# Retention gate tiles as raw fp32 strips with the decode row folded, and a reordering around seven waits

**Trace summary.** One profiled execution on the slowest core, in us unless ns is written; L12 is line 12 of the kernel. 1 busy time (PEld: TensorE's weight loads), 2 busy tenths in 40 slices (PEclk: granted clock), 3 DMA queues, 4 the chain that ended last, 5 costly groups with the idle time before them and its releaser, 6 DMA issues.

```text
span 376.0 us, 7560 instructions; the slowest of 8 cores (369.7 to 376.0 us)
## 1 busy us (share of the span) xinstructions
PE 351.3 (93%) x3060; PEld 266.1 (71%) x3060; DVE 267.8 (71%) x480; ACT 138.4 (37%) x312; POOL 39.3 (10%) x54
## 2 busy tenths in 40 slices
PE   0899997899999799999999989999999999999995
PEld 0799994468889668888888788566766655555553
DVE  3750999977956574779788887757220799999966
ACT  2659369275156766434344332030110221111100
POOL 0001246423024140000000000000000000000000
PEclk9999999899999989999999998999899999999999
DMA  7999656239009999579643629269386999999901
GB/s 193 334 334 331 225 178 183 102 103 282 24 4 293 296 293 335 143 235 320 238 145 115 222 85 282 82 207 312 154 292 207 329 349 329 348 340 341 356 27 29
DMA packets 15347, 84.59 MB, mean 225 GB/s; under 512 B 3118, under 2 KB 3792, under 8 KB 7120
## 3 DMA queue, kind: packets, MB, share of 16 engines
q1 hardware_dynamic: 14160, 79.39, 64.5%
q0 software_dynamic: 1152, 4.72, 4.0%
HBM read 83.15 MB, written 0.95 MB: 224 GB/s over the span
## 4 chain that ended last, share of the span: by engine, by line
PE 69%; DVE 14%; DMA 8%; ACT 4%; issue 3%; SPq 1%; DVEq 0%; ACTq 0%
PE pair L504 24%; DMA x_tok<-in_x_tok 6%; PE pair L513 5%; PE pair L476 4%; PE pair L477 4%; PE pair L478 4%; PE pair L604 3%; PE pair L837 3%; PE pair L650 2%; PE pair L817 2%; DMA ring_raw<-in_w_rg 2%; DVE ring_lo L220 2%; DVE fold L1531 2%; PE pair L725 2%; ACT square_junk L1051 2%
## 5 line engine op out<-in xcount | busy, mean ns | idle before, releaser
L220 DVE TENSOR_TENSOR ring_lo<-ring_raw,ring_hi 128x2048 fp32r<-128x2048 f32 (+2 forms) x17 | 34.2, 2013 | 19.9 <-ACT ring_hi L215 19.9
L476 PE MATMUL pair<-wq_hi,page_t_hi 128*128 128x260 f32 x128 | 38.7, 302 | 0.0
L477 PE MATMUL pair<-wq_hi,page_t_lo 128*128 128x260 f32 x128 | 36.2, 283 | 0.0
L478 PE MATMUL pair<-wq_lo,page_t_hi 128*128 128x260 f32 x128 | 36.2, 283 | 0.0
L1245 ACT ACTIVATE k_squares<-pair 128x512 f32<-128x512 f32 x32 | 19.2, 599 | 44.0 <-PE pair L478 42.8
L215 ACT ACTIVATE ring_hi<-ring_raw 128x2048 fp32r<-128x2048 f32 (+2 forms) x17 | 28.6, 1683 | 14.9 <-PE pair L563 5.3
L1589 DVE TENSOR_REDUCE page_ssq<-k_squares 128x8 f32<-128x512 f32 x32 | 21.7, 681 | 9.4 <-ACT k_squares L1245 9.2
L1531 DVE SCALAR_TENSOR_TENSOR fold<-ring_raw,padded,fold 128x512 f32<-128x512 f32 x31 | 23.3, 751 | 5.3 <-ACT padded L1309 3.8
L476 PEld LDWEIGHTS pair<-wq_hi,page_t_hi 128*128 128x128 f32 x128 | 24.1, 188 | 3.4 <-issue 1.5
L477 PEld LDWEIGHTS pair<-wq_hi,page_t_lo 128*128 128x128 f32 x128 | 24.1, 189 | 0.1
L478 PEld LDWEIGHTS pair<-wq_lo,page_t_hi 128*128 128x128 f32 x128 | 24.1, 188 | 0.0
(11 more groups left out here) (393 smaller groups left out, 882.5 us busy)
## 6 DMA issues: line engine op xcount, KB each, us to landing
ring_raw<-in_w_up SPq DMA_DIRECT2D x6, 1024.0 KB, 10.9
ring_late<-in_w_down SPq DMA_DIRECT2D x5, 1024.0 KB, 17.8
ring_raw<-in_w_down SPq DMA_DIRECT2D x5, 1024.0 KB, 20.3
ring_raw<-in_w_rv SPq DMA_DIRECT2D x4, 1024.0 KB, 7.3
ring_raw<-in_w_rg SPq DMA_DIRECT2D x4, 1024.0 KB, 7.8
ring_raw<-in_w_gr SPq DMA_DIRECT2D x4, 1024.0 KB, 7.5
ring_late<-in_w_up SPq DMA_DIRECT2D x4, 1024.0 KB, 8.7
ring_mid<-in_w_gm SPq DMA_DIRECT2D x3, 1024.0 KB, 13.3
```

Of the source, the lines that this page charges most:

```text
L220: self.nc.vector.tensor_tensor(self.low_of(g)[:, 0:k * c], self.raw_of(g)[:, 0:k * c], self.high[g % self.HI][:, 0:k * c].bitcast(F32), AL ...
L476: mm(out, xh, wh, start=(n == 0), stop=False, skip_group_check=True)
L477: mm(out, xl, wh, start=False, stop=False, skip_group_check=True)
L478: last = mm(out, xh, wl, start=False, stop=(n == len(pairs_of) - 1), skip_group_check=True)
```

**Old kernel.**

| what | us |
|---|---|
| median of 3 executions | 376.99 (376.72 to 379.27) |
| profiled execution, device time | 377.82 |
| its span on the slowest core (core 3) | 376.0 |
| spans of the 8 cores | 369.7 to 376.0 |
| PE busy | 351.3 (93%) |
| DVE busy | 267.8 (71%) |
| ACT busy | 138.4 (37%) |
| POOL busy | 39.3 (10%) |

**Computes.**

```python
xn = rms_norm(h, lp['norm_mix'])
rq, rk, rv, rg, qa, ckv, kr, gr, gm = split_cols(xn @ lp['w_in'])
# retention over rq, rk, rv (4 heads, state 128 x 256) gives o_ret
# latent attention over the prompt, or over the 32 pages of the sequence, gives o_mla

def finish_layer(h, o_ret, rg, o_mla, gr, gm, lp):
    o_ret = rms_norm(o_ret).reshape(B, T, RET_V_W)
    r = (jax.nn.silu(rg) * o_ret) @ lp['w_ret_o']
    m = o_mla.reshape(B, T, MLA_V_W) @ lp['w_mla_o']
    mixed = jax.nn.sigmoid(gr) * r + jax.nn.sigmoid(gm) * m
    h = h + mixed @ lp['w_out']
    u = jax.nn.relu(rms_norm(h, lp['norm_ffn']) @ lp['w_up'])
    return h + (u * u) @ lp['w_down']
```

**Modification.**

**Gate tiles.** The four retention gate tiles take the second way: raw strips on PE, and four folds of DVE per tile. `SPLIT` moves from the first `gr` tile to the first `rg` tile, which takes their four splits from ACT and DVE, and the tiles behind move through the ring's buffers, `gr` 0 to 2 into three middle buffers that no tile held before. A new `gate_row` sums the folded decode row into the same bank, ACT's sigmoid and DVE's silu product (`gate_in`) are cut into the strips and four pieces for the decode row. Own rows of x (`own_x`) are fetched and scaled earlier.

**Order.** The first tile is split in halves behind the first half of x; the query transposes stand behind the second key tile; DVE's splits of `x_tok` and of tiles are mixed with its key reductions; the states use two banks; the stack splits move into the first gate step; the pages per gate are cut by a table; the retention rows (`ret_row`) are taken out of `ret_out` and put ahead of three waits; the last MLP tile has two of its four row steps on PE.

```diff
-    SPLIT = FIRST["gr"]
+    SPLIT = FIRST["rg"]
-        seven, most = [4, 5, 6, 1, 2, 3, 0], [7, 8, 9, 10, 11, 12, 2, 3, 0, 4, 5, 6, 1]
+        seven, most = [4, 5, 6, 1, 2, 3, 0], [7, 8, 9, 10, 11, 12, 5, 6, 1, 2, 3, 0, 4]
...
+    state_bank = lambda h: bank(2 if h % 2 else 7)
+    CUT = (0, 2, 5, 7, 10, 13, 16, 18, 21, 23, 26, 29, NPG)
...
@@ tensor
         for t, (t0, n) in enumerate(TILES):
+            if t == 2:
+                turn_queries()
...
         def new_state(h):
             pe.wait_ge(o_out, h + 1)
             pe.wait_ge(kd_out, NT + 1)
-            wait(pe, sn_ready, h)
-            mm(bank(7)[:, (h % 2) * DV:(h % 2 + 1) * DV], k_new[:, h, :], o_tok[:, h, :], start=True, stop=True, skip_group_check=True).then_inc(sn_done, 1)
+            if h == 1:
+                pe.wait_ge(ab_out, 4)
+            wait(pe, sn_ready, h - 1)
+            mm(state_bank(h)[:, 0:DV], k_new[:, h, :], o_tok[:, h, :], start=True, stop=True, skip_group_check=True).then_inc(sn_done, 1)
...
-                    pe.wait_ge(sig_done, 2 * c - 2)
-            if c < 2:
-                tile(G["rg"] + n, bank(4)[0:OWN, :], *own(4 * half), half == 0, half == 1)
-            else:
-                pe.wait_ge(own_set, 3)
-                strips(G["rg"] + n, bank(4)[:, 0:256], lambda k: own_x[:, 4 * half + k, 0:NEW], half == 0, half == 1).then_inc(ring.used, 1)
+                    pe.wait_ge(sig_done, 2 * c)
+            pe.wait_ge(own_set, 3)
+            strips(G["rg"] + n, bank(4)[:, 0:256], lambda k: own_x[:, 4 * half + k, 0:NEW], half == 0, half == 1).then_inc(ring.used, 1)
+
+        def gate_row(c):
+
+            pe.wait_ge(ring.folded, ring.folds(G["rg"] + 2 * c + 1))
+            for i in range(4):
+                last = mm(bank(4)[32 * i:32 * i + 32, 256:256 + P], ones[:, 0:32], acc_a[c % 2][:, P * i:P * i + P], start=True, stop=True, skip_group_check=True)
+            last.then_inc(dsum, 1)
...
@@ vector
+        def gate_in(c):
+
+            dve.wait_ge(sig_done, 2 * c + 2)
+            for h in range(2):
+                strip = slice(NEW * h, NEW * h + NEW)
+                V.scalar_tensor_tensor(silu[0:NEW, 512 * c + 256 * h:512 * c + 256 * h + 256], bank(4)[strip, 0:256], r_strip[strip, 0:1], sig[strip, 3, :], ALU.mult, ALU.mult)
+            for i in range(4):
+                row = slice(32 * i, 32 * i + 2)
+                last = V.scalar_tensor_tensor(silu[NEW:OWN, 512 * c + P * i:512 * c + P * i + P], bank(4)[row, 256:256 + P], r_strip[row, 1:2], sig[row, 2, 0:P], ALU.mult, ALU.mult)
+            last.then_inc(silu_done, 1)
...
@@ SOFT
+        ret_row(3)
         pe.wait_ge(uv_in, 64)
         pe.wait_ge(lat_new, 2)
```

More of the change, by code:

```diff
@@ L452, in program @@
     WORK, MOST = [], 24
+    CUT = (0, 2, 5, 7, 10, 13, 16, 18, 21, 23, 26, 29, NPG)
     for n in range(12):
         WORK.append(("gate", n))
-        for page in range(NPG * n // 12, NPG * (n + 1) // 12):
+        for page in range(CUT[n], CUT[n + 1]):
             WORK.append(("page", page))
+            if n % 2 and page == (NPG - 1 if n == 11 else CUT[n] + 1):
+                WORK.append(("sums", n // 2))
             if page % GP == GP - 1:
@@ L784, in tensor @@
                 turn(bank(7)[:, HK:HK + P], page_keys(n), ident).then_inc(krp_turned, 1)
+            elif what == "sums" and n < 2:
+                gate_row(n)
             elif what == "sums":
@@ L861, in tensor @@
                 rope(n)
+            elif what == "ret_row":
+                ret_row(n)
             elif what == "ret":
@@ L1217, in page_hi @@
             copy(ct_hi[n % CT_PARTS][:], page_t(n)).then_inc(ct_hi_done, 1)
-        def gate(n):
-            g = G["rg"] + n
-            if n in (1, 3):
-                c = n // 2
-                act.wait_ge(ring.used, g + 1)
-                nc.scalar.activation(silu[:, c * 512:(c + 1) * 512], bank(4)[0:OWN, :], ACT.Sigmoid, scale=r_tok[0:OWN, 0:1]).then_inc(sig_done, 1)
         def gate_out(c):
-            act.wait_ge(dsum, SUMS["gate"] + c - 1)
+            act.wait_ge(dsum, SUMS["gate"] + c + 1)
             act.wait_ge(r_more, 7)
+            if c < 2:
+                wait(act, silu_done, c)
+                nc.scalar.activation(sig[:, 3, :], bank(4)[:, 0:256], ACT.Sigmoid, scale=r_strip[:, 0:1]).then_inc(sig_done, 1)
+                nc.scalar.activation(sig[:, 2, 0:P], bank(4)[:, 256:256 + P], ACT.Sigmoid, scale=r_strip[:, 1:2]).then_inc(sig_done, 1)
+                return
             nc.scalar.activation(sig[:, c - 2, :], bank(4)[:, 0:256], ACT.Sigmoid, scale=r_strip[:, 0:1]).then_inc(sig_done, 1)
@@ L1556, in gate @@
                 rsqrt(dve, y_o[0:OWN], t_o[0:OWN], ss_o[0:OWN], chain, N_CHAIN["o"], roots)
[L1557 to L1563 removed]
+            c, half = divmod(n, 2)
+            dve.wait_ge(own_set, 3)
+            fold(g, acc_a[c % 2], lambda k: own_x[:, 4 * half + k, NEW:NEW + 1], half == 0, SUMS["gate"] + c - 1)
             if 4 <= n < 4 + RH:
@@ L1591, in vector @@
                     page_lo(n + AHEAD)
-            elif what == "turn":
-                if n == 0:
-                    L(G["rg"] + 3)
+            elif what == "sums" and n < 2:
+                gate_in(n)
             elif what == "rope":
```

140 lines of the change are left out of this document (69 added, 71 removed).

**After the run.** Faster: a run takes 1.3% less time than it did.

The changed kernel takes **373.2 us** (median of 4 executions, 372.8 to 373.6) beside 378.1 for the kernel before (4 executions, 376.7 to 379.3). The ratio is 0.987, with a 95% interval of 0.983 to 0.992: some 4.9 us faster. The forecast was 369.6 with a range of 364 to 376. Its gain of 7.4 us was 2.5 too large; the time lies 3.6 above the forecast, as the median of before is also 1.1 higher here than the 376.99 it started from. Every median here is over executions in the faster of two states; in the other, some of the cores show a mean clock of 0.93 or less over their span.

The account below looks back on a forecast made before the run. PE was taken as the bound, busy 351.3 of 376.0 us. Terms -1.95 - 2.73 + 2.5 - 1.0 - 0.8 - 3.4 = -7.4 from 377.8 gave 370.4, less 0.8 to the median: 369.6 us, range 364 to 376.

Parts of the forecast that it names:

- The query transposes: Before the key tiles: transposes after two key tiles let the key tiles start earlier, a gain of 1.95 us.
- The state product: Ahead of the state product: two banks, early own_x and no gate tile splits on DVE remove a 2.73 us wait.
- rival 4: The first gate tile or own_x lands late and PE still waits at 129; 372.3 us, chance 0.06.
- The four gate tiles: First to fifth gate tile: fp32 strips make DVE the bound; fifth tile 2.5 us later, PE idle 5.4 in four pieces.
- rivals 1 and 3: Gate tiles: DVE keeps up, 364.2 us, chance 0.12; or DVE does not catch up, idle pieces recur behind, 375.0, chance 0.10.
- the ledger: DVE's listed work before it may release the fifth gate tile's bank: 30.2 us, so that tile starts 32.8 us in.
- a step inside the stretch that DVE bounds is largely covered: Gate tiles: a fall of the clock there costs little, up to PE's 5.4 us of idle time.
- The two prices of rules: fp32 gate tile: estimate 3.41 us, the row's 1.95 used; gate_in: 2.2 us by rows, 1.8 by formula.
- Rows ahead of waits and the last fold: Retention rows fill waits of 0.61 and 0.39, gain 1.0 us; one fold less at the kernel's end, gain 0.8.
- The clock: Falls from 2.4 to 1.2 GHz after idle pieces, 1.7 us each; slowest core's four become two uncovered, 3.4 us less.
- Rival 2: Four uncovered clock steps stay on the slowest core because there are more short waits; 373.0 us, chance 0.11.
- Rival 5: Slower: the clock stays at 1.2 GHz through the gate tiles; 391.6 us, chance 0.06.

Follow-up runs that it names:

- experiment 11: The changed kernel with the query transposes put back ahead of the key tiles; 375.6 us, ratio 0.993 to the kernel before.
- experiment 7: The changed kernel with the states in one bank again, each state product waiting for the update of the head ahead; ratio 0.984 to the kernel before.
- experiment 1: The changed kernel with the four retention gate tiles back to three products with splits, all reordering kept; 371.3 us, ratio 0.977.
- experiment 4: The changed kernel with retention rows 0 and 3 back behind their waits and one row step of the last tile on PE; 374.2 us, ratio 0.985.
- experiment 10: The changed kernel with ACT emptying the gates' bank, plus the first two gate_row steps one page later and other page cuts; 371.2 us, ratio 0.982.
- experiment 3: The changed kernel with the order of the start undone, first tile fetched and split ahead of the first part of x; 372.3 us, ratio 0.981.
- experiments 6: The changed kernel with gate_in's four decode row pieces replaced by one fill with zeros, decode row of the retention output left out; 369.4 us, ratio 0.978.
- experiment 9: The changed kernel with ACT copying raw strips and row out of the gates' bank, so PE waits for ACT instead of DVE; 369.7 us, ratio 0.977.

**Why the prediction came out as it did.**

Point by point, by its own steps.

*The query transposes:* 1.95 forecast, 1.5 measured by experiment 11 without clock. The order works as said; the 0.82 us of "issue" ahead of the first key tile, which no step had, is more than the difference.

*The state product:* 2.73 forecast; 2.3 on the clear cores (10.56 to 8.22), 3.3 on the slowest. Right in size. Of its two reasons the forecast needed only one: without the splits the wait is gone with one bank too (experiment 7), and with the splits it is gone with two banks and the new order (experiment 1). The first gate tile is not late, so rival 4 didn't happen.

*The four gate tiles:* +2.5 forecast; +3.5 measured on the clear core, +6.5 on the slowest. **This is the step that failed, as a term that was mis-sized.** Its mechanism is right: DVE becomes the bound, PE shows four waits, on the engines and at the places named, and they end with the fifth tile, so that rivals 1 and 3 didn't happen. Three sizes are wrong.

First, the ledger is too short. It puts the fifth tile 32.2 us behind the first (32.8 less the 0.6 ahead of it); the clear core has 34.4. The folds begin 6.0 us behind the first tile's start instead of 4.6, since the low parts of two pages stand ahead of them and wait for ACT, and ACT for PE: 1.4. `gate_in` takes 0.97 + 1.44 = 2.4 each instead of 2.2: 0.5 in all. DVE waits 0.39 + 0.35 for squares: 0.7. These come to 2.6; the whole that was missing is 2.2, so the other operations were put some 0.4 too long.

Second, the stretch before was taken 1.7 us shorter than it is, for the low clock at 129. But core 5 before, the only one with its clock at 1.00 there, needed 31.3 from the first to the fifth tile, and core 3 with the low clock 30.8. Core 5 has a wait instead, where the others have next to none:

```profile
PE pair L725 <- DVE page_t_lo L1535: 1.8, 1, 1.8
```

PE was hidden behind DVE's low parts of pages there already, and that step was free. These two errors point opposite ways. From the first tile to the fifth the forecast comes to 32.2 - (30.27 - 1.19) = 3.1 us more than before (1.19 is PE's way from 132.12 to the first tile at 133.31), and 3.5 were measured on the clear core: that this is close is luck.

Third, "a step inside the stretch that DVE bounds is largely covered" holds only for a short one. Where the low clock lasts 3.4 us, PE's wait ahead of the third tile takes it up: on core 2 of experiment 7 it shrinks from 1.84 to 0.51, and the stretch is 34.39 as without a step. Where it lasts 6.8 us, as on core 5 of the changed kernel, the wait gives only 0.6 (1.20 is left), and the stretch is 1.9 us longer. For while PE is slow, the pages that DVE works on come late and DVE starves with it: on core 5 it waits 2.33 us for a page's squares in place of 0.39. On the slowest core DVE is busy 30.1 of 37.3 us, on the clear one 30.0 of 34.4: the same work, with more idle time. A bound that lives on what PE delivers covers a slow PE only as far as PE had a wait to give.

The two prices of rules, beside their rows. All four tiles last 1.95 us where the clock held. The Trainium skill (FP8 and Floating Point Precision, TensorE Precision Notes) speaks of four passes for true fp32, from which the estimate of 3.41 was made; the trace does not agree with that estimate, and the row was the right choice. A piece of `gate_in` with 2 x 128 numbers takes 1.44 / 4 = 0.36 us, one of 64 x 256 takes 0.485. The Trainium skill (VectorE: DVE Perf Modes, the section on the TRN2 errata) has a fixed latency for each operation; the direction agrees, but the estimate of 1.8 us for `gate_in` from its formula is further off than the rows' 2.2.

*Rows ahead of waits and the last fold:* 1.0 + 0.8 forecast, 1.8 measured by experiment 4. Right. Some 0.4 more went between the last page and the value product, and 0.84 between the fifth tile and the last page, where no cost had been written down. There the forecast had overlooked the two waits of PE of 1.0 and 0.7 us at L784 and L504. No run here undoes what removed them; the table of pages per gate is a candidate, since experiment 10, which changes it again, has 0.55 us at a gate tile for ACT's `sig_new` on all eight cores.

*The start:* nothing forecast, nothing measured (experiment 3).

*The clock:* four steps on the slowest core before, two uncovered ones forecast, 3.4 us less. After, that core has one low stretch, and it costs some 2.0 of the 2.9 by which its gate stretch is longer than the clear one's; 0.85 is the "issue" gap. Beside core 1, core 3 lost 1.6, 1.0, 1.6 and 1.6 us before in the stages that hold its four steps, 5.7 in all, so that some 3.7 went. That is close, but the places differ. The forecast left the one around 222 and part of the one around 64; both are gone on all eight cores, the one around 222 with the wait at L784. What is left stands behind the gate stage's new waits, on cores 1, 2, 3 and 5.

So without the clock the forecast's terms sum to -4.0, and by the experiments and the clear cores they come to -1.5 - 2.3 + 3.5 - 1.8 - 1.2 = -3.3: 0.7 of the 2.8 us by which 377.8 - 7.4 missed 373.2. The rest is the core. Core 2 comes to its first product at 12.11, core 3 did at 10.97: 1.1 us. It needs 0.3 more up to the first state product, and it has the gap of 0.85 in the gate stretch. With the 0.7 that makes 3.0, and the clock gave 0.3 more than forecast: 2.7 of the 2.8. As long as some cores lose 5 us to their clock, they are the slowest whenever they started. With one low stretch left, the core that is slowest is one that also started late. The sum was made for core 3 and took over its early start.

Rival 2 (four steps stay, 373.0) meets the time but not the reason: no such four steps are there. Rival 5 took the gate stretch at the low clock throughout; core 2 has it for some 7 us.

**What to carry to other kernels.**

An engine that is busy for 71% of the whole can be full in the one stage where its work lies: make the ledger for the stage, count what its first instruction waits for, and take its lag for cover only as far as the covered engine has a wait to give, above all when its input comes from that engine. A wait on a full queue goes when work leaves that queue (experiments 6 and 7); a later meeting point doesn't shorten the queue (experiment 10), but handing the buffer back from another engine does help (experiment 9). When one edit takes away a wait, undo the others too before calling it the cause: experiments 1 and 7 each took one back, and the wait stayed away both times. And a short wait of PE costs more than its length, because the clock may fall behind it on some of the cores while the slowest of the eight is what is measured: moving the transposes out of a 2.67 us wait gave 1.5 us of wait and 1.6 to 2.9 of clock.

**What the runs showed of the hardware.**

Whether the clock falls behind a wait is not settled by the wait. The same 2.67 us ahead of the query transposes drop it on seven of eight cores in experiment 11 and leave it on core 4. In the changed kernel the first wait for the folds, 1.84 to 1.85 us on all eight cores, is followed by a fall on cores 1, 2, 3 and 5 and by none on 0, 4, 6 and 7. What decides it on a core stays open.

PE stands for 0.8 us in "issue", waiting for nothing that the profile shows, ahead of the first key tile on every core once the transposes are moved; with the transposes in front again the row is gone, so moving instructions can by itself open such a gap. Another one, 0.7 to 0.9 us ahead of the first page, stands on cores 1, 2 and 3 of the changed kernel and on no other; on core 1 of experiment 3, where the clock holds, 0.94 us of it makes the gate stretch 35.4 instead of 34.4. The cause was not tested.
